# Delta-rule stage: steps bound to inverse levels, and TensorE entering it without the stage barrier

## The edit

- The 20 places of the inverse each get named steps in place of an even spread. TensorE's wide products move: front 0 alone stays in level 0, front 3 goes to level 1, the key sum and the mean of the norm to level 2, its variance and the output gate to level 3, the bonus sum stays in level 4. For the last head tile the even spread is kept, with the gate's product later in the list.
- Key sum and bonus sum become steps of their own. In the entry the bonus product follows the twelfth projection tile, not the eleventh.
- TensorE enters the stage with no barrier; each of its first projections waits for the two banks of the convolution's output that it overwrites.
- VectorE multiplies the convolution's output out of a bank after each of the three early mixings, where it did all mixings first.
- The two rank tables (`w2`, `a2`) are loaded earlier, into memory that is no longer used by the second spectrum; that buffer is addressed in mirrored order for it.
- ScalarE loads its sigmoid table after the thirteenth tile, not after the last.

```diff
+            y_read = lambda n: (pool_done, n + 1)
...
-                    for n in range(EARLY if o else 0):
-                        mix_early(n)
                     for ch in range(HT):
+                        if o and ch < EARLY:
+                            mix_early(ch)
                         e.wait_ge(y_back, HT * o + ch + 1)
                         y = PS[:, 2 * ch:2 * ch + 2, 0:HALF]
                         if o:
-                            v.tensor_tensor(parity(yhT[:, ch, :]), parity(vh[:, 8 + ch, :]), y, ALU.mult)
+                            v.tensor_tensor(parity(yhT[:, ch, :]), parity(vh[:, 8 + ch, :]), y, ALU.mult).then_inc(pool_done, 1)
...
-            FRONT = [("f", k) for k in range(24)]
-            BEGIN = (0, 3, 5, 9, 12, 15, 18, 21, 24, 24)
-            BOTH = [("f", 0), ("f", 1)]
-            for k in range(12):
-                BOTH += [("p", k)] + [("f", f) for f in {4: (6, 7)}.get(k, (k + 2 + (k > 4),))]
-            BOTH += [("f", 15)]
+            KEY_SUM, BONUS, GATE = 25, 26, 6
+            FRONT = ((0, 1, 2), (3, 4), (5, KEY_SUM, 6, 7, 8), (9, 10, 11), (12, 13, 14), (BONUS, 15, 16, 17), (18, 19, 20), (21, 22, 23), ())
+            f, p = (lambda *ks: [("f", k) for k in ks]), (lambda *ks: [("p", k) for k in ks])
+            BOTH = (f(0), [], f(1), f(2),
+                    f(3), [], f(4), f(5),
+                    f(KEY_SUM) + p(0), f(6), p(1), f(7) + p(2) + f(8),
+                    p(3, GATE) + f(9), f(10, 11), f(12) + p(5), p(7),
+                    f(BONUS) + p(8) + f(13), f(14) + p(9), f(15) + p(10), p(11))
...
+            def load_ranks(e):
+                e.wait_ge(*mirror_read)
+                for dst, src in ((w2, t["rw_w2"][0].rearrange("d r c -> (d r) c")),
+                                 (a2, t["rw_a2"][0].rearrange("d r c -> (d r) c"))):
+                    e.dma_start(dst, src).then_inc(rank_in[0], 16)
 
             def sp(e):
                 for n, tile in enumerate(order):
+                    if n == HELD + SLOTS - 1:
+                        load_ranks(e)
                     if n == HELD + SLOTS + 1:
                         load_tables(e)
...
                     begin(i, front)
-                s.preload_act_table_set("sigmoid_and_others")
+                    if i == len(order) - 3:
+                        s.preload_act_table_set("sigmoid_and_others")
...
                 for n in range(HELD, 15):
+                    if n < HELD + SLOTS:
+                        e.wait_ge(*y_read(n % 4 // 2 + 1))
                     if n >= HELD + SLOTS:
                         e.wait_ge(rw_used, n - 3)
                     columns(PS[:, n % 4, :], chunk_split(e, base, n // SLOTS, n % SLOTS), (xhi, xlo)).then_inc(chunks_done, 1)
                     begin(n, front)
...
-            parts.append(dict(sp=sp, act=act, pe=pe, dve=dve, pool=pool, chunks=base + 15))
+            parts.append(dict(sp=sp, act=act, pe=pe, dve=dve, pool=pool, chunks=base + 15, starts=True))
```

More of the change, by code:

```diff
@@ L428, in stage_hyena @@
             filt = a(2, 2, TT, HYW)
-            Z = x[:, :, :].rearrange("p t (h c) -> p (t h) c", h=2).rearrange("p (f m r) c -> p f m r c", f=2, m=2)
+            Z = x[:, :, :].rearrange("p t (h c) -> p (t h) c", h=2).rearrange("p (f m r) c -> p f m r c", f=2, m=2)[:, :, ::-1]
             fw4, window = (x[:, 2 * k:2 * k + 2, :].rearrange("p t (h c) -> p (t h) c", h=2) for k in range(2))
@@ L444, in stage_hyena @@
             Yeven = [Eb, filt[:, 0, 0].rearrange("p (f r) c -> p f r c", f=2)]
-            net_in, tables_in = sem("filter_net_in"), sem("hy_tables_in")
+            net_in, tables_in = sem("filter_net_in_then_rank_tables_in"), sem("hy_tables_in")
             hy_scaled, hy_tile_free = sem("hy_scaled"), sem("hy_tile_free")
@@ L453, in stage_hyena @@
                 "half_spectrum", "half_spectrum_read", "even_half_kept", "second_filter_kept"))
-            pool_step, pool_done = sem("hy_pool_step"), sem("hy_pool_done")
+            pool_step, pool_done = sem("hy_pool_step"), sem("hy_pool_done_then_y_banks_read")
             rw_scaled, rw_used = sem("rw_tile_scaled"), sem("rw_tile_free")
             early_u = lambda n: vh[:, n, :]
+            y_read = lambda n: (pool_done, n + 1)
             y_spec, y_back = sem("y_spectrum"), sem("y_back")
@@ L829, in stage_hyena @@
             parts.append(dict(sp=sp, act=act, pe=pe, dve=dve, pool=pool, chunks=base + 12, end=base + 14 + HELD, starts=True))
-            return raw, (y_back, 2 * HT), (rw_scaled, rw_used, early_u)
+            return raw, (y_back, 2 * HT), (rw_scaled, rw_used, early_u), (y_spec, 4), y_read, net_in
         dve_count, act_count, pool_count = [0], [0], [0]
@@ L840, in reduce_angle, with stage_rwkv @@
             link(v.tensor_scalar(A, A, PI_CLAMP, -PI_CLAMP, ALU.min, ALU.max))
-        def stage_rwkv(raw, x_read, mixing):
+        def stage_rwkv(raw, x_read, mixing, mirror_read, y_read, net_in):
             DECAY = math.exp(-0.5)
@@ L873, in stage_rwkv @@
             id64, g2 = b(RC), b(SEQ)
+            rank_in = net_in, 128 + 32
             rw_scaled, rw_used, _ = mixing
@@ L898, in stage_rwkv @@
             TURNED = (3, 4, 5, 0, 1, 2, 6)
-            FRONT = [("f", k) for k in range(24)]
-            BEGIN = (0, 3, 5, 9, 12, 15, 18, 21, 24, 24)
-            BOTH = [("f", 0), ("f", 1)]
-            for k in range(12):
-                BOTH += [("p", k)] + [("f", f) for f in {4: (6, 7)}.get(k, (k + 2 + (k > 4),))]
-            BOTH += [("f", 15)]
+            KEY_SUM, BONUS, GATE = 25, 26, 6
[6 more added lines that the diff above has]
+                    f(BONUS) + p(8) + f(13), f(14) + p(9), f(15) + p(10), p(11))
+            assert len(BOTH) == 4 * LV
             HA, HB, HC, HD = (PS[:, n, :] for n in range(4, 8))
@@ L943, in spread, with steps_of @@
                 return m.rearrange("p (o c) -> p o c", o=1).broadcast_to([P, n, RC])
[L945 to L951, removed]
+            def steps_of(ht, n):
+                if ht + 1 < HT:
+                    return [(kind, k, ht + 1 if kind == "f" else ht - 1) for kind, k in BOTH[n] if kind == "f" or ht > 0]
+                todo = [step for k in range(12) for step in ((("p", k, ht - 1), ("y", k // 2, None)) if k % 2 and k < 11
+                                                             else (("p", k, ht - 1),))] + [("y", k, None) for k in (5, 6)]
+                at = lambda m: -(-m * len(todo) // (4 * LV))
+                return todo[at(n):at(n + 1)]
             def beside(ht, n, front, post, early):
-                todo = steps_of(ht)
-                at = lambda m: -(-m * len(todo) // (4 * LV))
-                for kind, k, h in todo[at(n):at(n + 1)]:
+                for kind, k, h in steps_of(ht, n):
                     if kind == "y":
@@ L963, in begin @@
             def begin(i, front):
-                if i >= 6:
-                    for _, k in FRONT[BEGIN[i - 6]:BEGIN[i - 5]]:
-                        front(0, k)
+                for k in FRONT[i - 6] if i >= 6 else ():
+                    front(0, k)
             def load_tables(e):
@@ L972, in load_tables @@
                                  (levels, c["rw_level"].rearrange("m p c -> p m c")), (id64, c["rw_ident"]),
-                                 (restart, c["restart"][0]),
-                                 (w2, t["rw_w2"][0].rearrange("d r c -> (d r) c")),
-                                 (a2, t["rw_a2"][0].rearrange("d r c -> (d r) c")), (g2, t["rw_g2"][0])):
+                                 (restart, c["restart"][0]), (g2, t["rw_g2"][0])):
                     e.dma_start(dst, src).then_inc(rw_in, 16)
+            def load_ranks(e):
[3 more added lines that the diff above has]
+                    e.dma_start(dst, src).then_inc(rank_in[0], 16)
             def sp(e):
                 for n, tile in enumerate(order):
+                    if n == HELD + SLOTS - 1:
+                        load_ranks(e)
                     if n == HELD + SLOTS + 1:
@@ L1119, in front_pe @@
                     if k == 0:
-                        e.wait_ge(rw_in, 128)
+                        e.wait_ge(*rank_in)
                         e.wait_ge(lora_act, 2)
@@ L1123, in front_pe @@
                         wait(e, zu_kept, 3 * ht - 1)
+                        e.wait_ge(*y_read(HT))
                     else:
@@ L1128, in front_pe @@
                         wide((HA, HB)[d], (a2 if k else w2)[r, cs], ur[13 if k else 12][r, :]).then_inc(lora, 1)
-                elif k == 5:
+                elif k == KEY_SUM:
                     e.wait_ge(sigs, 4 * ht + 3)
@@ L1132, in front_pe @@
                     wide(HA, half_ones[:, :], ksq).then_inc(kk_step, 1)
-                elif k == 12:
+                elif k == BONUS:
                     e.wait_ge(bonus_in, ht + 1)
@@ L1142, in post_pe @@
                     wide(HC, half_ones[:, :], yo).then_inc(y_step, 1)
-                elif k == 2:
+                elif k == GATE:
```

(6 more changed lines are left out.)

## The computation

```python
def rwkv_step(S, inp):
    r, w, k, v, kk, a = inp
    sa = jnp.einsum('dbhvk,dbhk->dbhv', S, -kk)
    S = S * w[..., None, :] + sa[..., :, None] * (kk * a)[..., None, :] + v[..., :, None] * k[..., None, :]
    y = jnp.einsum('dbhvk,dbhk->dbhv', S, r)
    return S, y

def rwkv_mixer(u, mu, w0, w2, a0, a2, g2, k_k, k_a, r_k, gn_w, gn_b):
    u = u + mu * (0.5 * (shift_prev(u) + shift_next(u)) - u)
    r, k, v, wd_f, wd_b, ad_f, ad_b, gd = jnp.split(u.astype(f32), RW_OFFSETS, axis=-1)
    d = w0[:, None, None, :] + jnp.einsum('dblr,drc->dblc', jnp.tanh(jnp.stack([wd_f, wd_b])), w2)
    decay = jnp.exp(-math.exp(-0.5) * jax.nn.sigmoid(d))
    a = jax.nn.sigmoid(a0[:, None, None, :] + jnp.einsum('dblr,drc->dblc', jnp.stack([ad_f, ad_b]), a2))
    g = jax.nn.sigmoid(gd) @ g2
    ...
    # scan of rwkv_step forwards and backwards, normalisation over each head, bonus, times g
```

## The kernel as it stood

| | |
|---|---|
| time before, median of 3 runs | 2359.4 us (2353.46 to 2362.21) |
| profiled execution | 2353.79 us, span 2351.8 us |
| TensorE busy | 2277.6 us, 97% of the span |
| VectorE busy | 1581.8 us, 67% |
| ScalarE busy | 1004.6 us, 43% |
| chain that ended last | TensorE 77%, VectorE 11%, issue 6% |
| delta-rule stage | about 200 to 510 us of the span |

### Its profile

How to read it: one execution, slowest core, us unless ns; L and a number is a source line. 1 busy time by engine, 2 the same in 40 slices (tenths; PEclk the granted TensorE clock), 3 DMA queues, 4 the chain that set the end, 5 groups by cost and what they waited for, 6 DMA issues and landing times.

```text
span 2351.8 us, 46405 instructions
## 1 busy us (share of the span) xinstructions
PE 2277.6 (97%) x19244; PEld 1977.7 (84%) x19244; DVE 1581.8 (67%) x2420; ACT 1004.6 (43%) x1686; POOL 539.4 (23%) x286
## 2 busy tenths in 40 slices
PE   8999988889999999999999999999999999999998
PEld 6677777778889999887989999887888879999887
DVE  4678656553269996477669996443677769998452
ACT  3224444332235554235635554233555634555232
POOL 3212333324440002451140002442000021001442
PEclk9999999999999999999999999999999999999999
DMA  7213100023333333341223333223222123334222
GB/s 206 58 39 89 35 4 4 22 63 93 109 97 91 107 108 125 94 130 25 75 90 91 108 108 124 93 98 106 72 64 72 55 89 88 105 105 126 99 99 81
DMA packets 260203, 202.75 MB, mean 86 GB/s; under 512 B 13942, under 2 KB 239837, under 8 KB 259616
## 3 DMA queue, kind: packets, MB, share of 16 engines
q1 hardware_dynamic: 255450, 190.28, 27.0%
q10 hardware_dynamic: 4550, 9.55, 1.3%
HBM read 196.13 MB, written 2.10 MB: 84 GB/s over the span
## 4 chain that ended last, share of the span: by engine, by line
PE 77%; DVE 11%; issue 6%; ACT 3%; POOL 2%; DVEq 1%; DMA 1%; SPq 0%; ACTq 0%; POOLq 0%
PE psum_banks L305 22%; PE psum_banks L307 21%; PE psum_banks L306 21%; PE psum_banks L1234 1%; PE psum_banks L3425 1%; PE psum_banks L585 1%; PE psum_banks L1114 1%; PE psum_banks L2017 1%; PE psum_banks L2780 1%; PE psum_banks L577 1%; PE psum_banks L592 1%; DVE hidden L2169 1%; DVE held_weights_lo L2382 1%; DVE ffn_buffer L2155 1%; DVEq L251 1%
## 5 line engine op out<-in xcount | busy, mean ns | idle before, releaser
L284 POOL TENSOR_TENSOR weights_lo<-weight_ring,weights_hi 128x1024 fp32r<-128x1024 f32 x143 | 350.5, 2454 | 1167.2 <-ACT weights_hi L2211 595.9
L305 PE MATMUL psum_banks<-x_by_channel_hi,weights_hi 128*128 128x256 f32 (+1 forms) x1460 | 492.1, 337 | 7.3 <-DVEq L251 3.1
L307 PE MATMUL psum_banks<-x_by_channel_hi,weights_lo 128*128 128x256 f32 (+1 forms) x1460 | 482.5, 330 | 0.0
L306 PE MATMUL psum_banks<-x_by_channel_lo,weights_hi 128*128 128x256 f32 (+1 forms) x1460 | 481.9, 330 | 0.0
L305 PEld LDWEIGHTS psum_banks<-x_by_channel_hi,weights_hi 128*128 128x128 f32 x1460 | 276.9, 190 | 41.9 <-issue 9.3
L273 ACT ACTIVATE weights_hi<-weight_ring 128x1024 fp32r<-128x1024 f32 x145 | 153.3, 1057 | 361.8 <-PE psum_banks L307 353.5
L307 PEld LDWEIGHTS psum_banks<-x_by_channel_hi,weights_lo 128*128 128x128 f32 x1460 | 277.0, 190 | 26.3
L306 PEld LDWEIGHTS psum_banks<-x_by_channel_lo,weights_hi 128*128 128x128 f32 x1460 | 277.3, 190 | 24.6 <-issue 1.2
L305 PE MATMUL psum_banks<-x_sum_hi,held_weights_hi 128*128 128x256 f32 x912 | 256.5, 281 | 1.8 <-issue 1.8
L306 PE MATMUL psum_banks<-x_sum_lo,held_weights_hi 128*128 128x256 f32 x912 | 256.4, 281 | 0.0
L307 PE MATMUL psum_banks<-x_sum_hi,held_weights_lo 128*128 128x256 f32 x912 | 255.7, 280 | 0.0
(11 more groups left out here) (541 smaller groups left out, 4750.2 us busy)
## 6 DMA issues: line engine op xcount, KB each, us to landing
weight_ring<-in_ffn_w_in SPq DMA_DIRECT2D x88, 512.0 KB, 4.0
weight_ring<-in_ffn_w_down SPq DMA_DIRECT2D x66, 512.0 KB, 3.5
weight_ring<-in_w_in SPq DMA_DIRECT2D x43, 512.0 KB, 3.8
weight_ring<-in_hgrn_w_in SPq DMA_DIRECT2D x32, 512.0 KB, 4.0
weight_ring<-in_ffn_w_gate SPq DMA_DIRECT2D x22, 512.0 KB, 3.8
weight_ring<-in_ffn_w_up SPq DMA_DIRECT2D x22, 512.0 KB, 4.9
weight_ring<-in_ple_w_gate SPq DMA_DIRECT2D x16, 512.0 KB, 3.4
x_by_token<-in_x SPq DMA_DIRECT2D x8, 512.0 KB, 4.8
```

The lines of the kernel that those rows point to most:

```text
L284: nc.gpsimd.tensor_tensor(wlo[:, j % SPLITS, :], ring[:, j % SLOTS, :], whi[:, j % SPLITS, :].bitcast(F32), ALU.subtract).then_inc(lo_done, 1)
L305: nc.tensor.matmul(bank, lh, rh, start=first, stop=False, skip_group_check=onto)
L306: nc.tensor.matmul(bank, lh, rl, start=False, stop=False, skip_group_check=onto)
L307: return nc.tensor.matmul(bank, ll, rh, start=False, stop=last, skip_group_check=onto)
```

## Expected

TensorE was taken to bound the kernel with its total work unchanged, so only its idle time could be won: 6.1 us at the entry and 3 in the inverses, 2359.4 - 9.1 = 2350.3 us, range 2342 to 2357.

## Measured

| | median | range |
|---|---|---|
| before | 2357.93 us | 2353.46 to 2362.21, 6 runs |
| after | 2346.88 us | 2343.02 to 2349.64, 6 runs |

The account below looks back on a forecast made before the run.

Parts of the forecast that it names:

- within: Whole kernel: the case that its time changes by no more than 0.5% either way; chance 0.60, against 0.36 for faster.
- Barrier: Stage entry: TensorE stands 2.8 us at the barrier; without it the first projection starts earlier, 2.7 us off.
- Bonus product: Stage entry: TensorE stands 2.3 us for the bonus's input; one more projection tile ahead removes the wait, 2.3 us off.
- Table load: Entry's end: 1.28 us load between last tile and transposes, moved two tiles earlier into ScalarE's idle time, 1.1 us off.
- Inverse: Middle head tiles, levels 2 and 3: moved wide products cover 1.5 us of TensorE waits; 4.5 us over three tiles, counted 3.
- The slower end: Inverse: five placements in three tiles each wait 1 us for ScalarE or VectorE, 15 us back, near 2368 us; slower 0.04.

## Looking back

### Why the prediction was right, and where its terms were off

The forecast was 2350.3 us, 9 us faster than 2359.4, by taking idle time from TensorE: 6.1 us at the delta-rule stage's entry and 3 us in the inverses. Measured were 2346.88 us and 11.1 us by the medians (ratio 0.9949, interval 0.9938 to 0.996), inside the forecast range and at the bound of half a per cent, for which "within" had been held likelier. Of the 3.4 us between forecast and result, 1.5 are the base: the kernel before took 2357.93 us over all six runs.

**Main cause.** Two independent parts won about the same. With the new entry alone the kernel took 0.9975 (0.9966 to 0.9985) of the time before, with the new places in the inverse alone 0.9975 (0.9964 to 0.9985); together 0.9949. At the entry it is TensorE's idle time, as forecast: the waits at the barrier, for the bonus's input and behind the table load, 2.83, 2.26 and 0.77 us, fell to 0.27, 0 and 0.17, two new ones of 0.87 and 0.29 came, and by traces 4.2 us were won. In the inverses it is for the most part not idle time: the same products took TensorE less time, 3.0 of 3.5 us in the first three head tiles. The premise that TensorE's total work does not change, so that only idle time can be won, held at the entry and failed in the inverses.

**Barrier, 2.7 us forecast.** TensorE's wait at the barrier fell by 2.56 us, as forecast, but 0.9 us of it came back within two projections, so about 1.6 us were won. The step that failed took the rest of the entry as unchanged. An earlier projection brought GpSimd's split of the next weights forward onto VectorE's mixing, which took 2.67 us where it takes 0.75; ScalarE and then TensorE waited for it. With the barrier put back alone the mixing took 0.75 us again, TensorE's wait was gone, and the first Gram product came 3.31 us later, of which a fall of the clock explains 1.7. The Trainium skill ("SBUF — State Buffer", section "SBUF: two separate sides") says that a VectorE operation with two SBUF inputs and a GpSimd operation that reads SBUF hold a shared port pair one after the other. The trace agrees: the mixing ended 0.55 us after GpSimd's split ended (206.68 + 2.50 and 207.06 + 2.67).

**Bonus product, 2.3 us forecast.** One projection later it waited for nothing; 1.9 us arrived, since at the projection that now goes ahead of it a wait of 0.3 us for the weights' low halves came to light. The term was about right.

**Table load, 1.1 us forecast.** It gave 0.59 us. The step that failed priced it by the load's own 1.28 us on the chain. TensorE had only 0.77 us of idle time at that point (0.17 left afterwards); its own transposes, some 4.6 us, ran beside the load. With load and bonus put back the first Gram product came 4.31 us later, of which a fall of the clock explains 1.7 and a later start of the stage 0.2: 2.4 us for the two.

**Inverse, 3 us forecast for three tiles.** The mean over traces gives 0.7, 1.2 and 1.6 us for these three, 3.5 us, and 0.8 us for the last tile, for which nothing had been counted; its old value rests on one trace. The size was right, by luck: the way to it was another. The waits named (0.47, 0.63, 0.40 us) were filled with wide products (512 columns) as forecast. But in tiles 2 and 3 a new wait of 1.67 us came at the inverse's end, as long as the three together: VectorE's last addition stands behind two steps there, one of which takes 1.80 us while GpSimd's front products start. Moving these two steps behind the addition changed nothing: the wait went on to the maps with 2.13 us, and the kernel took 2347.02 us. In the second tile TensorE's idle time so rose from 2.57 to 3.05 us, and the inverse still got shorter, since TensorE's busy time fell from 29.95 to 28.51 us. Rows show part of it: two pairs of wide products in one place took 1.92 us, one pair between small products 1.06; 128 small products in a row took 2.98 us, 64 between two wide pairs 1.55. Fewer waits over 0.1 us, five in place of seven, may be another part: the last product ahead of a wait counts as busy for some 0.2 us, where small products in a row start 0.02 us apart. What each is worth was not tested.

**The slower end.** It was feared that the placed wide products would wait themselves, 1 us at each of five places. In the second tile they waited 0.25 us in one place, and 0.60 us in another that the trace puts down to no engine; in the third none waited over 0.1 us. The price was paid at the last places, by VectorE.

**What stays open.** The traces account for about 4.2 us at the entry and 4.2 in the four inverses, 8.4; measured were 11.1 by the medians (12 by the ratio, 9 to 15). A second trace of the kernel before shows two candidates for the rest. Its entry took 5.1 us longer than the changed kernel's and not 4.2, since its first rank product waited 0.9 us for a table's transfer, a wait which the change ends and the forecast did not count. And from the first Gram product to the last tile's first state-map product it took 220.40 us; the changed kernel with bonus and table load put back took 214.52, both with no fall of the clock in that stretch: 5.9 us less, 5.0 of it in the inverses. Together that would be 11 us; but these are single traces, and their stretches differ by up to 1 us with the same program. Falls of TensorE's clock are a third candidate. In the entry they came behind the barrier's wait in two of four traces that have it and behind the bonus's wait in two of four, each time 1.7 us, and never where the wait was gone. The second trace of the kernel before had none, and it was not tried to keep TensorE busy through the waits. That the change also won time through the clock is suggested, not shown.

### What to carry to other kernels

Price a removed step by the idle time that the waiting engine has at that point, not by the step's length on the chain: the 1.28 us load was worth 0.6 us. When an engine is let go earlier, follow what it sets off on the others, and look for what that now falls on. When work is placed into waits, compare the engine's busy time as well as its idle time: here the filled waits came back in one place, and the gain was that the same products took less time. What is owed at the end of a section stays owed in whatever order the last steps stand.

### What the runs showed of the hardware

- A two-input VectorE operation that took 0.75 us alone took 2.67 us beside one GpSimd operation. At the inverse's end another (L1440, 0.68 us at its fastest) took 1.80, and GpSimd's second product (L1425) took 1.72 us where it took 1.28 in the first head tile:

```profile
355.34 1.26 POOL L1424 TENSOR_TENSOR rwkv_buffer<-rwkv_buffer,rwkv_buffer 128x512 f32<-128x512 f32 x1 [12.23 <-DVEq L1399]
355.35 1.80 DVE L1440 TENSOR_TENSOR rwkv_buffer<-rwkv_buffer,rwkv_buffer 128x512 f32<-128x512 f32 x1
356.56 1.72 POOL L1425 TENSOR_TENSOR rwkv_buffer<-rwkv_out_by_channel,rwkv_buffer 128x512 f32<-128x512 f32 x1
```

  (timeline after the change, second head tile).
- The same products of 64x64 and of wide tiles took TensorE 29.95 to 30.06 us in the second tile's inverse with the wide products at their old places, and 28.51 to 28.65 us at their new ones.
- TensorE's granted clock fell to its lower level for some 3.4 us behind waits of 2.3 and 2.8 us in some executions and not in others, with the same instructions ahead. A fall cost 1.5 to 1.7 us at the entry and on the transposes, and little in the chain of state steps (6.80 us from first to last step against 6.45 without). In the last tile's inverse the traces with a fall took 0.5 to 2.4 us longer than those without (32.47 and 34.17 against 31.99 with the old places, 33.63 against a mean of 31.21 with the new). A single pair of traces can so differ by 3 us with no cause in the change.
